# Masks, attention outputs and norm 2's tiles transposed by DMA instead of TensorE

### What is the reference?

```python
xn = rms_norm(h, norm1_g)
z_a, q, c_kv, q_idx, k_idx, w_idx, gates = split(xn @ w_in)
y_a = spatial_gating_unit(gelu(z_a), ...)              # branch A
# branch B: per query the 256 best keys by an indexer score
score = einsum("th,ths->ts", w_idx, relu(q_idx . k_idx)); sel = top_k(score, 256)
att = (q @ w_uk) . c_kv[sel];  p = softmax(att);  y_b = (p . c_kv[sel]) @ w_uv
g_a, g_b = sigmoid(gates)
h = h + (g_a * (y_a @ w_oa) + g_b * (y_b @ w_ob)) @ w_out
hn = rms_norm(h, norm2_g)
h = h + (silu(hn @ w_ff_gate) * (hn @ w_ff_up)) @ w_ff_down
return rms_norm(h, final_g)
```

### Which lines change?

The transposes of the masks, of the attention outputs and of norm 2's tiles, and their evictions by ScalarE and VectorE, are left out. In their place SyncE issues `dma_start_transpose` from SBUF to SBUF: one for each mask (128 KB to 1 MB), one for each head (128 x 1024, bf16, 256 KB) once its 8 outputs are normalised, and one for each tile of norm 2 (128 x 2048, 512 KB). Attention outputs are kept in two buffers of a head each. The reload of `yaT` now stands in SyncE's program behind the transpose of head 14. TensorE waits for head 15 only ahead of its first matmuls with `ybT`, and for tiles 4 to 7 of norm 2 ahead of FFN unit 2. The diff, cut:

```diff
-    Ons = [V(181 * KB + s * 256, [128], BF16) for s in range(4)]
+    On8 = [V(a * KB, [8, 128], BF16) for a in (50, 182)]
...
+        def mask_turn(i):
+            sp.wait_ge(v_M, i + 1)
+            o = 2 * i * (i + 1)
+            sp.dma_start_transpose(out=MT[:, o:o + 4 * (i + 1), :], in_=Mtm[:, 0:512 * (i + 1)]).then_inc(d_mt, 16)
+
         for u in range(NU):
+            if u in MASK_AT:
+                mask_turn(MASK_AT[u])
...
+        mask_turn(7)
...
-        for h in range(1, 13):
-            sp.wait_ge(p_QK, NH * h)
-            q_load(h + 3)
+        def turn_head(h):
+            sp.wait_ge(v_On, 8 * (h + 1))
+            sp.dma_start_transpose(out=ybT[:, h, :].rearrange("p (a b) -> p a b", a=8), in_=On8[h % 2].rearrange("p a b -> p (a b)")).then_inc(d_yb[h % 2], 16)
+
+        for h in range(1, 16):
+            if h < 13:
+                sp.wait_ge(p_QK, NH * h)
+                q_load(h + 3)
+            turn_head(h - 1)
...
         sp.wait_ge(d_ys, 128)
+        sp.wait_ge(d_yb[0], 128)
         sp.dma_start(out=yaT, in_=y_d.rearrange("a p n -> p a n")).then_inc(d_ya, 16)
+        turn_head(15)
...
-        sp.wait_ge(p_tr, 64 + 16)
+        for T in range(8):
+            sp.wait_ge(v_xn, 32 + T + 1)
+            sp.dma_start_transpose(out=hnT[:, :, T * 128:(T + 1) * 128], in_=xn2[T % 2]).then_inc(d_hn[T % 2], 16)
+        for k in range(2):
+            sp.wait_ge(d_hn[k], 64)
...
-                if n == 0 and i >= 2:
-                    pe.wait_ge(a_mt, mt_first[i - 1])
                 for k in range(4):
                     N = items_before(i) + n + k
                     pe.wait_ge(a_R, N + 1)
                     pe.matmul(ps[4 + seg % 2][32 * k:32 * k + 32, :], lhsT=Sm[i % 2][:, item(n + k)[2], :], rhs=Rs[N % 8],
                               start=n % 16 == 0, stop=n % 16 == 12).then_inc(p_S, 1)
 
-        def mask_transposes(i):
-            pe.wait_ge(v_M, i + 1)
-            pe.wait_ge(a_sc, segs_before(min(i + 2, 8)))
-            for m, (k0, nk) in enumerate(mt_groups(i), mt_first[i]):
-                fill(mask_fill(i, m - mt_first[i]))
-                if m >= 1:
-                    pe.wait_ge(a_mt, m)
-                for k in range(nk):
-                    last = pe.transpose(out=psb[mask_bank(i)][:, k * 128:(k + 1) * 128], in_=Mtm[:, (k0 + k) * 128:(k0 + k + 1) * 128], identity=identb[:])
-                last.then_inc(p_mt, 1)
-
-        scores(0)
         for i in range(8):
-            if i < 7:
-                scores(i + 1)
-            else:
-                fill(16 * (NU - 4))
-            mask_transposes(i)
+            scores(i)
         fill(16 * NU)
 
 
-        u = 0
-        pe.wait_ge(a_mt, mt_first[8])
+        pe.wait_ge(v_M, 8)
...
+            if G == NH:
+                pe.wait_ge(v_ones, 3)
...
-        def turn_out(p):
-            b = bank()
-            pe.wait_ge(v_On, 2 * p + 2)
-            for B in (2 * p, 2 * p + 1):
-                last = pe.transpose(out=psb[b][:, B % 2 * 128:(B % 2 + 1) * 128], in_=Ons[B % 4], identity=identb[:])
-            last.then_inc(p_To, 1)
...
             mm_k(ps[b0][:, :], lambda kc: WM[0][pn % 3][:, kc, cs], lambda kc: yaT[:, kc, tsl], 16).then_inc(p_mx, 1)
+            if u == 0:
+                pe.wait_ge(d_yb[0], 128)
+                pe.wait_ge(d_yb[1], 128)
             mm_k(ps[b0 + 1][:, :], lambda kc: WM[1][pn % 3][:, kc, cs], lambda kc: ybT[:, kc, tsl], 16).then_inc(p_mx, 1)
...
-        def h_transposes(T):
-            pe.wait_ge(v_xn, 32 + T + 1)
-            for half in range(2):
-                if T:
-                    pe.wait_ge(a_ev if half == 0 else v_ev, 32 + T)
-                for k in range(8):
-                    kc = half * 8 + k
-                    last = pe.transpose(out=psb[6 + half][:, k * 128:(k + 1) * 128], in_=xn2[T % 2][:, kc * 128:(kc + 1) * 128], identity=identb[:])
-                last.then_inc(p_tr, 1)
...
                 if u == 0 or u == 2:
-                    pe.wait_ge(a_ev, 36 if u == 0 else 40)
-                    pe.wait_ge(v_ev, 36 if u == 0 else 40)
+                    for k in range(2):
+                        pe.wait_ge(d_hn[k], 32 if u == 0 else 64)
...
-        def mask_evict(i):
-            for m, (k0, nk) in enumerate(mt_groups(i), mt_first[i]):
-                evict_fill(mask_fill(i, m - mt_first[i]) // 16)
-                act.wait_ge(p_mt, m + 1)
-                o = 2 * i * (i + 1) + k0
-                act.copy(out=MT[:, o:o + nk, :], in_=psb[mask_bank(i)][:, 0:nk * 128].rearrange("p (a b) -> p a b", a=nk)).then_inc(a_mt, 1)
...
-        def take_turned(p):
-            act.wait_ge(p_To, p + 1)
-            act.copy(out=ybT[:, p // 4, p % 4 * 256:(p % 4 + 1) * 256], in_=psb[turn_bank[p]][:, 0:256]).then_inc(a_yb, 1)
...
+        act.wait_ge(d_mt, 128)
...
             if T >= 2:
-                act.wait_ge(p_tr, 64 + 2 * T - 2)
+                act.wait_ge(d_hn[T % 2], 16 * (T // 2))
...
             if i:
-                dve.wait_ge(p_mt, mt_first[i])
+                dve.wait_ge(d_mt, 16 * i)
...
+            if i == 0 and h >= 2:
+                dve.wait_ge(d_yb[h % 2], 16 * (h // 2))
             dve.reciprocal(out=rcp[:, 0:1], in_=ps[4 + B % 2][:, 128:129]).then_inc(v_ch, 1)
             dve.wait_ge(v_ch, ch.up())
-            if B >= 4:
-                dve.wait_ge(p_To, B // 2 - 1)
-            dve.tensor_scalar(out=Ons[B % 4], in0=ps[4 + B % 2][:, 0:128], scalar1=rcp[:, 0:1], scalar2=None, op0=ALU.mult).then_inc(v_On, 1)
+            dve.tensor_scalar(out=On8[h % 2][:, i, :], in0=ps[4 + B % 2][:, 0:128], scalar1=rcp[:, 0:1], scalar2=None, op0=ALU.mult).then_inc(v_On, 1)
...
+        dve.wait_ge(d_mt, 128)
+        dve.memset(Vaug[1][:, :, 128:129], 1.0).then_inc(v_ones, 1)
...
-        def take_h(T):
-            dve.wait_ge(p_tr, 64 + 2 * T + 2)
-            dve.tensor_copy(out=hnT[:, 8:16, T * 128:(T + 1) * 128], in_=psb[7][:, 0:1024].rearrange("p (a b) -> p a b", a=8)).then_inc(v_ev, 1)
...
```

More of the change, by code:

```diff
@@ L219, in build_program @@
                                               sem("p_S"), sem("a_sc"))
-    v_M, p_mt, a_mt = sem("v_M"), sem("p_mt"), sem("a_mt")
+    v_M, d_mt = sem("v_M"), sem("d_mt")
     d_qT, d_wuk, d_wuv = sems("d_qT", 4), sems("d_wuk", 2), sems("d_wuv", 2)
@@ L224, in build_program @@
     v_ones, p_pj, a_pj, v_pj = sem("v_ones"), sem("p_pj"), sem("a_pj"), sem("v_pj")
-    p_QK, a_E, v_PT, p_PV, v_On, p_To, a_yb = (sem("p_QK"), sem("a_E"), sem("v_PT"), sem("p_PV"), sem("v_On"),
-                                               sem("p_To"), sem("a_yb"))
+    p_QK, a_E, v_PT, p_PV, v_On, d_yb = (sem("p_QK"), sem("a_E"), sem("v_PT"), sem("p_PV"), sem("v_On"),
+                                         sems("d_yb", 2))
+    d_hn = sems("d_hn", 2)
     d_bsb, d_ws = sem("d_bsb"), sem("d_ws")
@@ L250, in segs_before @@
         return i * (i + 1) // 2
[L252 to L261, removed]
     HG = [(i, sg) for i in range(8) for sg in range(i + 1)]
@@ L290, in chunk_at @@
         return half_at(G) // 2 if half_at(G) is not None and half_at(G) % 2 else None
[L292 to L298, removed]
     PIECES = (4, 14, 25)
@@ L317, in build_program @@
     chunk_bank = {c: 6 + c % 2 for c in range(16)}
-    turn_bank, piece_bank = {}, {}
+    piece_bank = {}
     for G in range(NG + 8):
-        f, p, k = half_at(G), pair_at(G), piece_at(G)
+        f, k = half_at(G), piece_at(G)
         if f is not None and f % 2 == 0:
@@ L323, in build_program @@
             pj_free.append((a_pj if f // 2 % 2 == 0 else v_pj, f // 4 + 1))
-        if p is not None:
-            turn_bank[p] = 6 + len(pj_free) % 2
-            pj_free.append((a_yb, p + 1))
         if k is not None:
@@ L338, in fill_mms @@
         return (N + 1) * NU_SC * 16 // NI
[L340 to L344, removed]
+    MASK_AT = {fill_mms(items_before(i + 2) - 1) // 16: i for i in range(7)}
     def fill_dram(u):
@@ L491, in pool_program @@
                 pool.wait_ge(p_PV, NG)
-                pool.wait_ge(p_To, 64)
+                pool.wait_ge(d_yb[0], 128)
+                pool.wait_ge(d_yb[1], 128)
                 pool.wait_ge(d_ys, 128)
@@ L762, in pe_program @@
                 half_chunk(half_at(G))
-            if pair_at(G) is not None:
-                turn_out(pair_at(G))
             if piece_at(G) is not None:
@@ L769, in pe_program @@
         pe.wait_ge(v_On, 128)
-        pe.wait_ge(a_yb, 64)
         pe.wait_ge(v_sv, 32)
@@ L809, in pe_program @@
             out_sum(17 + 2 * T)
-            if T >= 2:
-                h_transposes(T - 2)
         u = didx = dd = 0
@@ L833, in pe_program @@
                 mm_k(ps[2 * u % 4 + 1][:, :], lambda kc: WU[pidx % 2][:, kc, cs], lambda kc: hnT[:, kc, tsl], 16).then_inc(p_f, 1)
-                if u < 2:
-                    h_transposes(6 + u)
                 u += 1
@@ L946, in scores @@
             score_copy(i, i)
-        def mask_evict(i):
-            for m, (k0, nk) in enumerate(mt_groups(i), mt_first[i]):
```

(26 more changed lines are left out.)

### What did one profiled run look like?

How to read it: one execution, slowest core, us unless ns; L and a number is a source line. 1 busy time by engine, 2 the same in 40 slices (tenths; PEclk the granted TensorE clock), 3 DMA queues, 4 the chain that set the end, 5 groups by cost and what they waited for, 6 DMA issues and landing times.

```text
span 2871.6 us, 54388 instructions; the slowest of 8 cores (2866.0 to 2871.6 us)
## 1 busy us (share of the span) xinstructions
PE 2755.8 (96%) x18770; PEld 1434.7 (50%) x18770; DVE 1401.7 (49%) x2566; ACT 1165.7 (41%) x2082; POOL 165.2 (6%) x141
## 2 busy tenths in 40 slices
PE   4999999999999989999999999999999999999998
PEld 2554333333333448888888444444444444444443
DVE  3771477787695958888877322241111112102105
ACT  4771688777776137777788100021000000000002
POOL 1120000000000000000000000000000000000000
PEclk9999999999999999999999999999999999999999
DMA  8668256654545852323120989916836857572782
GB/s 204 186 163 150 45 101 111 115 115 97 109 76 105 160 123 46 76 47 76 32 76 9 180 146 174 194 49 84 95 50 82 87 74 93 59 92 46 85 111 117
DMA packets 297525, 289.90 MB, mean 101 GB/s; under 512 B 44848, under 2 KB 261936, under 8 KB 289968
## 3 DMA queue, kind: packets, MB, share of 16 engines
q0 software_dynamic: 215264, 147.43, 41.3%
q1 hardware_dynamic: 82000, 139.00, 15.7%
HBM read 383.49 MB, written 50.33 MB: 151 GB/s over the span
## 4 chain that ended last, share of the span: by engine, by line
PE 88%; DVE 6%; ACT 2%; issue 2%; DMA 1%; DVEq 0%; ACTq 0%; POOL 0%; SPq 0%; POOLq 0%
PE ps L106 50%; PE ps L610 11%; PE ps L739 4%; PE ps L561 4%; PE ps L727 4%; PE ps L709 4%; PE ps L607 4%; DVE arena L1127 3%; PE ps L624 3%; PE ps L644 2%; PE ps L538 1%; ACT arena L988 1%; DMA arena<-w_in 1%; ACT arena L941 1%; DVE arena L1168 1%
## 5 line engine op out<-in xcount | busy, mean ns | idle before, releaser
L106 PE MATMUL ps<-arena 128*128 128x512 bf16 (+1 forms) x8256 | 1502.2, 340 | 8.8 <-DVE arena L1309 4.6
L106 PEld LDWEIGHTS ps<-arena 128*128 128x128 bf16 x8256 | 732.7, 98 | 744.4 <-issue 18.2
L610 PE MATMUL ps<-arena 128*128 128x512 bf16 x2048 | 465.7, 380 | 0.8 <-ACT arena L919 0.7
L1127 DVE TENSOR_SCALAR_CACHE_REDUCE arena<-arena 128x512 bf16<-128x512 f32 (+7 forms) x160 | 418.0, 2613 | 19.8 <-DVE arena L1121 1.3
L941 ACT ACTIVATE arena<-ps,arena 128x512 bf16<-128x512 f32 x576 | 361.2, 695 | 143.9 <-PE ps L624 122.9
L988 ACT ACTIVATE arena<-ps 128x512 bf16<-128x512 f32 x576 | 339.7, 600 | 105.2 <-PE ps L727 79.5
L1018 ACT ACTIVATE arena<-ps 128x512 f32<-128x512 f32 x88 | 52.6, 598 | 795.8 <-PE ps L106 795.8
L1309 DVE TENSOR_TENSOR arena<-ps,arena 128x512 bf16<-128x512 f32 x88 | 60.9, 692 | 542.7 <-PE ps L106 542.7
L610 PEld LDWEIGHTS ps<-arena 128*128 128x128 bf16 x2048 | 190.8, 98 | 242.3 <-issue 33.4
L1234 DVE TENSOR_TENSOR arena<-arena 128x512 bf16<-128x512 bf16 x576 | 234.4, 420 | 64.6 <-ACT arena L988 46.0
L739 PE MATMUL ps<-arena 128*128 128x129 bf16 x2304 | 230.1, 222 | 10.9 <-DVE arena L1234 9.8
(11 more groups left out here) (139 smaller groups left out, 1631.0 us busy)
## 6 DMA issues: line engine op xcount, KB each, us to landing
arena<-w_in POOLq DMA_DIRECT2D x22, 2048.0 KB, 21.5
arena<-x_all SPq DMA_DIRECT2D x38, 1024.0 KB, 6.2
arena<-w_ff_gate POOLq DMA_DIRECT2D x22, 1024.0 KB, 15.6
arena<-w_ff_up POOLq DMA_DIRECT2D x22, 1024.0 KB, 20.1
arena<-w_ff_down POOLq DMA_DIRECT2D x12, 1536.0 KB, 22.7
g_s<-arena SPq DMA_DIRECT2D x64, 256.0 KB, 2.3
arena<-g_s SPq DMA_DIRECT2D x64, 256.0 KB, 8.3
v_s<-arena SPq DMA_DIRECT2D x32, 256.0 KB, 3.1
```

The costliest lines, as they stand in the source:

```text
L106: last = pe.matmul(out, lhsT=lhsT(kc), rhs=rhs(kc), start=kc == 0, stop=kc == n - 1)
L610: mm = pe.matmul(ps[6 + u % 2][:, :], lhsT=WF[u // 8 % 2][:, kc, c * 128:(c + 1) * 128], rhs=xnT[:, kc, th * 512:(th + 1) * 512], start=kc ...
L1127: dve.tensor_scalar(out=Mtm[:, 0:nk], in0=sc[:, 0:nk], scalar1=mid[:, c], scalar2=0.0, op0=ALU.is_gt, op1=ALU.add, accum_out=cnt[:, cc]).t ...
```

### How long did it take before?

| what | us |
|---|---|
| time, median of 3 | 2872.61 |
| span of the profiled execution, slowest core | 2871.6 |
| TensorE busy (PE) | 2755.8 (96%) |
| VectorE, ScalarE busy | 1401.7 and 1165.7 |
| attention, 1070 to 1590: PE, DVE, ACT busy of 520 | 497.9, 406.0, 408.3 |
| mixing, 1610 to 1840: PE busy of 230, DMA share | 228.2, 0.98 |
| last bisection (tile 7) begins, its mask is ready | 910.4, 1027.7 |
| reload of branch A's result (SyncE, L425) issued | 1474.9 |
| first loads of w_oa and w_ob (GpSimd, L496) issued | 1572.3 |
| SyncE's first load after the last QK (L431) | 1593.8 |

### What happened to the run time?

Faster: a run takes 0.74% less time than it did.

The changed kernel takes 2850.73 us (median) where the kernel before took 2874.54 beside it: a ratio of 0.9926 (0.9914 to 0.9939), some 21 us less. A second set of runs gave 2851.19 against 2872.48, ratio 0.9918 (0.9884 to 0.9952). The medians are of all executions and the ratios of the fast ones alone; beside the first four experiments the kernel before took 2899.4 us with two of its cores some 28 us behind, so these four are compared with the changed kernel by stage.

A forecast was written before the change was run, and what follows sets the result against it. The prediction took TensorE to bound the kernel almost everywhere; 17 (masks) + 18 (attention) + 8 (output projection tail) - 8 (reload) = 35 us less than 2872.6 gave 2838 us, with 2824 to 2925 holding it 8 times in 10.

The forecast's parts named there:

- Masks: Mask transposes leave TensorE: almost the whole 19 us won, counted as 17, projections ending about when the last mask is ready.
- Attention: Head output transposes leave TensorE, busy 498 of 520 us there: 18 us come back.
- Start of mixing: Branch A's reload waits for head 14's transpose, starting about 22 us before TensorE wants it: 8 us lost.
- Norm 2: Tail of output projection: 8 us won, copies for tiles 4 to 7 hidden behind two FFN units, 13.8 us.
- The other side: Transposing copies at 15 us per tile: norm 2 some 55 us late, masks 25 more, about 2930 us; over 2% slower: 0.21.

The follow-up runs named there:

- the first four experiments: Changed kernel with reload early (2846.63 us), norm 2 on TensorE (2848.82), second gate/up panel loads held (2875.41), or bank turns kept in attention (2865.1 to 2869.6).

### Why was the prediction right in its direction and too high in its sum?

The forecast was 2838 us, 35 less than before, within 2824 to 2925; measured were 2850.7, some 21 less.

**The main cause.** TensorE bounds the kernel, and taking the masks' 144 transposes from it, 11.2 us busy with 8.2 us of waits ahead of them, is most of what was won: with the masks' copies alone the kernel took 2854.9 us against 2872.5, 17.6 less, where the whole change wins 21. The other two parts leave little: on the mean core the heads win 22.2 us in attention and lose 12.9 at the start of mixing, and norm 2 wins 4.3 and loses 8.4, 5.2 us in sum.

**Masks: the size right, one reading off.** The forecast counted 17 us: the transposes and their waits, with the projections ending at about the time of the last mask. The mean core wins 21.4, the time 17.6. The last mask was no limit: in the changed kernel it is ready at 1014.9 us on the slowest core, and the projections end at 1024.6. The difference between 21.4 and 17.6 is the spread of the cores: the bisection on VectorE waits for the previous mask's copy, 34.6 us in all on the slowest core and 21.2 on the fastest, and on the slowest TensorE waits 4.3 us for it in turn.

**Attention: the size right, the reason wrong.** The forecast took the group's 17.6 us busy plus 1.0 idle as the price of 128 transposes. But short matmuls in a row overlap: each counts 219 ns, and norm 2's 128, in runs of 16, show 8.4 us together. So the 17.6 us of 128 in scattered pairs are more than they cost. Of 22.2 us won, 14.1 were a wait that stood under another line: branch A's gating pieces waited for a PSUM bank, because the pairs of transposes shifted whose turn each bank was. With the pairs' turns, one short matmul and ScalarE's eviction kept at each place and the transposes still gone, that wait came back (15.7 us), and attention took 547.7 us instead of 526.9. The other 8.1 us are near the 8.4 of transposes in a row. That the forecast of 18 came close to 22.2 is luck.

**Start of mixing: 8 us of loss forecast, 12.9 measured.** It was foreseen that branch A's reload would run into the first loads of w_oa and w_ob. TensorE waits 12 to 18 us for it. The step that failed is the start of the reload, put together with the first weight loads and about 22 us before TensorE wants it. The reload has to wait until head 14's transposing copy has landed. That copy is issued with the first weight loads and itself takes 6.4 to 10.4 us (3.1 in quiet), so the reload starts 10 to 15 us ahead of its use; then it takes some 27 us instead of 17.7. Started with the weight loads it would have been about 7 us late on the slowest core (an estimate: 1532.8 + 27.3 against 1553.4), which is near the 8 forecast. The other thing missed is that head 15's copy runs into the same burst and lands 20.7 us after its issue. It hid behind the reload: with the reload issued early again, only 4.1 us came back, while TensorE waited 4.6 to 7.8 us for that copy and then ran more of its work at the lower clock (on core 0 58 matmuls in two stretches of granted clock 0.76 and 0.77). The lower clock is no part of the 12.9: from attention's last matmul to the first output sum TensorE works 3.6 us at it in the kernel before and 3.8 in the changed one, while its idle time there grows from 4.3 to 17.4 us (means of 8 cores).

**Norm 2: the wrong sign, 8 us of gain forecast, 4.1 of loss measured.** The step that failed was pricing the transposing copy like a plain one in a quiet stretch (3.8 us for 512 KB) and finding it hidden behind 13.8 us of FFN work. In quiet it does take 4.2 us. But the last tile is normalised only after the last output sum, so its copy is issued at 1913.8 us, 6.3 us before TensorE wants it and not 13.8, and six after 2 MB of gate and up weights. It lands 18.9 us later, and TensorE waits 12.6 us (7.6 to 12.6 by core) and then works 4.3 us at half the clock on the mean core, where the kernel before does not drop. With these loads held back, the last copy landed in 4.3 to 4.4 us and the wait was gone (0.4 us at most was left), at the price of a wait for the weights; with norm 2 back on TensorE the stretch from the first output sum to the last SiLU took 972.3 us, as before, instead of 976.4.

The Trainium skill, page DMA: Bandwidth & Descriptors, section Issuing engines are not separate DMA queues, says that transfers started by different engines end up on the same 16 DMA engines and interleave. The traces agree: a copy issued by SyncE goes from 4.3 to 18.9 us with GpSimd's loads.

**The other side** (a transposing copy of 15 us per tile, 2930 us) didn't come: on the slowest core three tiles' copies, in quiet, took 4.2 to 4.3 us; the others met traffic, and the last two, issued beside the weights, took 18.5 and 18.9. TensorE waited once for norm 2's tiles, until the last one had landed. The sum there has a slip: 120 us against eight times 6.9 leaves 65 us late and not 55, and with 55 the terms give 2918 us.

### What carries over to other kernels?

Work moved from the bounding engine to DMA is won in full only where the copy's landing has slack in the traffic of that very stretch; look for what is issued in the microseconds before it, and price it there, not by its quiet time. Ask also what stands behind the copy in its queue: here a later load in the same queue started up to 10 us late behind it. Where two waits end together, undoing one shows only the difference to the next. And before costing an instruction in a rotation of buffers, look at the waits of the others in the rotation: removing it can win more under another line than under its own.

### What was not expected of the hardware?

- A transposing copy in quiet lands nearly like a plain one (4.2 us for 512 KB; the plain store of 512 KB takes 3.8 before), but it moves small packets and holds the DMA engines longer. The hardware queue went from 82000 packets, 139.00 MB and 15.7% to 134224, 152.11 MB and 19.7%: 52224 packets for 13.1 MB, 251 bytes each, and 4.0% of the span for them, about 8.7 us of all 16 engines per MB against 3.2 for the rest (worked out from these rows; collisions are in it). In quiet stretches the difference is smaller: 5.3 us per MB for a norm tile's copy of 0.52 MB in the changed kernel, and 3.4 for the plain reload of 4.19 MB in the kernel before (share times length over MB, from the two stretches below).

```profile
1887.90:1892.10 4.20, 4.20 (x21) 1.93 (x20) 4.10 (x6) 0.20 (x1) 0.00 (x0) 1.00 0.66 125
```

```profile
1474.86:1492.53 17.67, 17.67 (x231) 14.15 (x229) 13.13 (x39) 15.05 (x29) 0.00 (x0) 1.00 0.80 255
```

- SyncE can be held while it issues such a copy. Issuing 256 KB takes 1.2 us in quiet and 12.4 us for head 15's, with the reload and the weight loads in flight; the loads behind it in SyncE's program start that much later.
- The Trainium skill, page DMA: Bandwidth & Descriptors, section Latency and other measured facts, gives a transposing DMA with a non-contiguous middle dimension 261 GB/s, measured in one kernel. No run here shows that rate: 512 KB in 4.2 us from issue to landing are 125 GB/s; that has the start and the completion in it, and it is what the kernel waits for.
- The clock drops at the start of mixing with or without a long wait. In the changed kernel, after 18 us of waiting, TensorE's granted clock was 0.60 for the next 5 us, and its first matmuls there started 0.43 us apart, as at 1.2 GHz; by 1576 us it was at 2.4 GHz. In the kernel before, where no wait there is longer than 1.1 us, the clock was 0.51 for 7 us just behind attention, with 15 matmuls in it, after 7 us in which TensorE was busy for 5.08. At norm 2 it drops only behind a long wait: 4.3 us of work at half the clock on the mean core of the changed kernel, none before, and none with norm 2 back on TensorE. Stretches (us; PE, PEld, DVE, ACT, POOL busy; PEclk; DMA share; GB/s), the changed kernel on core 0 and then the kernel before on core 7:

```profile
1553.00:1571.00 18.00, 0.47 (x5) 0.35 (x6) 0.52 (x2) 0.00 (x0) 0.00 (x0) 0.54 1.16 232
1571.00:1576.00 5.00, 5.00 (x15) 1.85 (x15) 0.00 (x0) 0.00 (x0) 0.39 (x1) 0.60 1.29 213
1576.00:1600.00 24.00, 24.00 (x113) 10.88 (x112) 6.92 (x10) 0.00 (x0) 1.90 (x2) 1.00 1.10 189
```

```profile
1590.00:1597.00 7.00, 5.08 (x66) 3.70 (x63) 4.46 (x13) 4.01 (x8) 0.00 (x0) 1.00 1.21 138
1597.00:1604.00 7.00, 5.94 (x15) 2.06 (x16) 0.00 (x0) 0.37 (x1) 2.29 (x2) 0.51 1.11 199
```
